# Squares of the second and the final norm summed over channel tiles by GpSimd, one statistics matmul a chunk

### What is the reference?

```python
def _rmsnorm(x, g):
    y = x * lax.rsqrt(jnp.mean(x * x, axis=-1, keepdims=True) + RMS_EPS)
    return y * g
...
x = x + gt1 * ((ga * y_a + gb * y_b) @ w_o)          # output projection, 1024 x 1024
h2 = _rmsnorm(x, norm2_g) * (1 + sc2) + sh2          # second norm
f_g, f_u = split(h2 @ w_gu)                          # 1024 x 5632
x = x + gt2 * ((silu(f_g) * f_u) @ w_down)           # 2816 x 1024
return _rmsnorm(x, final_g)                          # final norm
```

### Which lines change?

After each unit of the output projection and of the last down stage, ScalarE squares that tile into one of two float32 buffers, and GpSimd adds the eight squares of a chunk one after another: seven additions of 128x512 float32, the last with a bfloat16 result, in one of two buffers. The statistics group is one matmul on that sum. The output projection's units of chunk 0 now all come before those of chunk 1.

```diff
@@ -240,13 +240,11 @@
 
     def wo(r, after):
         if r == 0:
-            o = [(m, 0) for m in range(4)] + [(m, 1) for m in range(4)] + [(m, 0) for m in range(4, KD)]
-        elif r == 1:
-            o = [(m, 1) for m in range(4, KD)]
+            o = [(m, 0) for m in range(KD)]
         else:
             o = [(m, r) for m in range(KD)]
         for (m, rr) in o:
-            s.append(("wo", m, rr))
+            s.extend([("wo", m, rr), ("sq", "sq2", rr, m)])
             after()
 
     def nothing():
@@ -260,19 +258,18 @@
                 s.append(left.pop(0))
         return left, one
 
-    def pipeline(units, sq, st, ap):
+    def pipeline(units, st, ap):
         units(0, nothing)
-        s.append((sq, 0))
         units(1, nothing)
-        s.extend([(st, 0), (sq, 1)])
+        s.append((st, 0))
         for r in range(2, NR):
             left, one = appliers(ap, r - 2)
             units(r, one)
             while left:
                 one()
-            s.extend([(st, r - 1), (sq, r)])
-
-    pipeline(wo, "sq2", "st2", "h2")
+            s.append((st, r - 1))
+
+    pipeline(wo, "st2", "h2")
     gu(0, 0, 0)
     gu(0, 1, 0)
     s.extend([("h2", 2, k) for k in range(KD)])
@@ -321,10 +318,10 @@
 
     def last(r, after):
         for m in range(KD):
-            s.append(("dn", 3, m, r))
+            s.extend([("dn", 3, m, r), ("sq", "sqf", r, m)])
             after()
 
-    pipeline(last, "sqf", "stf", "out")
+    pipeline(last, "stf", "out")
     s.extend([("out", 2, k) for k in range(KD)])
     s.append(("stf", 3))
     s.extend([("out", 3, k) for k in range(KD)])
@@ -356,7 +353,7 @@
     "d_wada00", "d_wada01", "d_wada10", "d_wada11", "d_wada20", "d_wada21", "d_wada30", "d_wada31",
     "d_bgc", "d_bg0", "d_bg1", "d_bg2", "d_gtc", "d_gt0", "d_gt1", "d_xr0", "d_xr1", "d_xr2", "d_xr3",
     "d_ot0", "d_ot1", "d_ot2", "d_ot3", "d_ot4", "d_ot5", "d_ot6", "d_ot7",
-    "zeroed", "csilu", "setup", "square_a", "square_d", "rstd", "xhat", "dot", "modul", "h_act", "h_dve", "h_pool",
+    "zeroed", "csilu", "setup", "square_a", "square_d", "added", "rstd", "xhat", "dot", "modul", "h_act", "h_dve", "h_pool",
     "sigm", "u_out", "stap", "conv_act", "conv_bf", "ln_act", "ln_dve", "s_out", "gcopy", "sc_dve", "sc_act",
     "gate_sig", "gate_dve", "mix_out", "bg_silu", "bg_dve", "x_out", "norm_dve", "silu_g", "ff_out", "gt_silu", "gt_dve", "o_tile",
 )
@@ -411,7 +408,7 @@
         cactH = f32ap(O_H1, 512)
         ringG = [f32ap(O_H1 + 2048, 256), f32ap(O_H2, 256), f32ap(O_H2 + 1024, 256)]
         modq = f32ap(O_H2 + 2048, 96)
-        sq2 = [bfap(O_N2SQ + i * 1024, TU) for i in range(8)]
+        sqx, total, totalb = ring32(O_N2SQ, 2), f32ap(O_N2SQ + 4096, TU), [bfap(O_N2SQ + 6144 + i * 1024, TU) for i in range(2)]
         rstdn, tmpn = ring32(O_N2, 2), ring32(O_N2 + 4096, 2)
         cactF, ringF, modh2 = f32ap(O_CF, 1024), ring32(O_CF + 4096, 2), f32ap(O_CF + 8192, 16)
         abuf = [bfap(O_AB + g * 24576, 6 * S) for g in range(2)]
@@ -574,9 +571,8 @@
 
             def stat(name, src, r):
                 out = take(6, (name, r))
-                for k in range(KD):
-                    w.wait_ge(*at(src, r, k))
-                group(out, [(ones_d, sq2[k]) for k in range(KD)], (name, r))
+                w.wait_ge(*at(src, r))
+                group(out, [(ones_d, totalb[r % 2])], (name, r))
 
             def gu(g, j, r):
                 i = 11 + j // 2
@@ -619,9 +615,9 @@
                 elif kind == "wo":
                     wo(*a)
                 elif kind == "st2":
-                    stat("st2", "sq2", *a)
+                    stat("st2", "total_sq2", *a)
                 elif kind == "stf":
-                    stat("stf", "sqf", *a)
+                    stat("stf", "total_sqf", *a)
                 elif kind == "gu":
                     gu(*a)
                 elif kind == "dn":
@@ -634,8 +630,8 @@
         @block.scalar
         def _(e):
             w = Waits(e, sems)
-            n_glu, n_sc, n_gu = {"i": 0}, {"i": 0}, {"i": 0}
-            old_u, old_acc, old_ff, old_cv = {}, {}, {}, {}
+            n_glu, n_sc, n_gu, n_sq = {"i": 0}, {"i": 0}, {"i": 0}, {"i": 0}
+            old_u, old_acc, old_ff, old_cv, old_sq = {}, {}, {}, {}, {}
 
             def sq1_tile(k, r):
                 w.wait_ge(*at("x", r, k // 4))
@@ -759,12 +755,15 @@
                 e.activation(out=gsb[1], in_=psum("gb", m, r), func=AF.Sigmoid, bias=vcol(C_BGATE + 8 + m)).then_inc(
                     *sig_of("gate_sig", ("sgb", m, r), ("freed", "gb", m, r)))
 
-            def squares(name, x_key, mm_old, r):
-                for k in range(KD):
-                    w.wait_ge(*at(*x_key, k, r))
-                    if mm_old:
-                        w.wait_ge(*at(*mm_old))
-                    e.activation(out=sq2[k], in_=xk(k, r), func=AF.Square).then_inc(*sig_of("square_a", (name, r, k)))
+            def square(name, r, k):
+
+                i = n_sq["i"] % 2
+                n_sq["i"] += 1
+                w.wait_ge(*(at("xwo", k, r) if name == "sq2" else at("xdn", 3, k, r)))
+                if i in old_sq:
+                    w.wait_ge(*at("added", *old_sq[i]))
+                old_sq[i] = (name, r, k) if k > 0 else (name, r, 1)
+                e.activation(out=sqx[i], in_=xk(k, r), func=AF.Square).then_inc(*sig_of("square_a", (name, r, k)))
 
             def rstd_n(name, r, old):
                 w.wait_ge(*at("mm_" + name, r))
@@ -827,8 +826,8 @@
                     bg_silu(*a)
                 elif kind == "gate":
                     gate(*a)
-                elif kind == "sq2":
-                    squares("sq2", ("xwo",), ("mm_st2", a[0] - 1) if a[0] else None, a[0])
+                elif kind == "sq":
+                    square(*a)
                 elif kind == "st2":
                     rstd_n("st2", a[0], ("xn", a[0] - 2, 7) if a[0] > 1 else None)
                 elif kind == "h2":
@@ -837,8 +836,6 @@
                     gu(*a)
                 elif kind == "gt_c":
                     gt_c()
-                elif kind == "sqf":
-                    squares("sqf", ("xdn", 3), ("mm_stf", a[0] - 1) if a[0] else None, a[0])
                 elif kind == "stf":
                     rstd_n("stf", a[0], ("ot", a[0] - 2, 7) if a[0] > 1 else None)
 
@@ -1202,6 +1199,25 @@
                 e.tensor_scalar(out=hk(k, r), in0=xstk(k, r), scalar1=gm[:, k:k + 1], scalar2=mod[:, k:k + 1],
                                 op0=ALU.mult, op1=ALU.add).then_inc(*sig_of("h_pool", ("h1", r, k)))
 
+            def add(name, r, k):
+
+                i = k % 2
+                w.wait_ge(*at(name, r, k))
+                if k == 1:
+                    w.wait_ge(*at(name, r, 0))
+                    if r > 0 or name == "sqf":
+                        w.wait_ge(*(at("total_" + name, r - 1) if r else at("total_sq2", 3)))
+                    e.tensor_tensor(out=total, in0=sqx[0], in1=sqx[1], op=ALU.add).then_inc(*sig_of("added", ("added", name, r, 1)))
+                elif k < KD - 1:
+                    w.wait_ge(*at("added", name, r, k - 1))
+                    e.tensor_tensor(out=total, in0=total, in1=sqx[i], op=ALU.add).then_inc(*sig_of("added", ("added", name, r, k)))
+                else:
+                    w.wait_ge(*at("added", name, r, k - 1))
+                    if r > 1:
+                        w.wait_ge(*at("mm_st2" if name == "sq2" else "mm_stf", r - 2))
+                    e.tensor_tensor(out=totalb[r % 2], in0=total, in1=sqx[i], op=ALU.add).then_inc(
+                        *sig_of("added", ("added", name, r, k), ("total_" + name, r)))
+
             def cvp_zero(j):
                 if j > 1:
                     w.wait_ge(*at("v", j - 2, 3))
@@ -1218,6 +1234,8 @@
                 elif kind == "h1":
                     h1_tile(1, a[0])
                     h1_tile(5, a[0])
+                elif kind == "sq" and a[2] > 0:
+                    add(*a)
                 elif kind == "sc_g" and a[1] == 0:
                     cvp_zero(a[0])
                 elif kind == "load":
```

### What does the profiler show before the change?

How to read it: one execution, slowest core, us unless ns; L and a number is a source line. 1 busy time by engine, 2 the same in 40 slices (tenths; PEclk the granted TensorE clock), 3 DMA queues, 4 the chain that set the end, 5 groups by cost and what they waited for, 6 DMA issues and landing times.

```text
span 965.4 us, 13393 instructions; the slowest of 8 cores (953.9 to 965.4 us)
## 1 busy us (share of the span) xinstructions
PE 894.6 (93%) x4416; PEld 398.9 (41%) x4416; DVE 490.8 (51%) x876; ACT 292.6 (30%) x437; POOL 38.3 (4%) x67
## 2 busy tenths in 40 slices
PE   1578989999899999999998999999999999999993
PEld 0133434444344344444443444444444444444441
DVE  2835735667765566755764232381114521135576
ACT  2444465646322322224662111101110011100252
POOL 0421010000000000000000000000000000000000
PEclk9589989999999999999999999999999999999997
DMA  8964466552456464262411433131122211110036
GB/s 268 289 172 131 90 134 119 109 117 53 110 161 200 150 194 115 83 128 64 81 29 41 102 77 66 17 71 33 33 44 44 43 33 33 34 33 1 1 121 228
DMA packets 39810, 92.98 MB, mean 96 GB/s; under 512 B 4416, under 2 KB 25152, under 8 KB 35392
## 3 DMA queue, kind: packets, MB, share of 16 engines
q1 hardware_dynamic: 34704, 60.57, 20.6%
q0 software_dynamic: 5040, 31.57, 18.4%
HBM read 106.78 MB, written 8.39 MB: 119 GB/s over the span
## 4 chain that ended last, share of the span: by engine, by line
PE 76%; DMA 11%; DVE 5%; issue 3%; ACT 3%; SPq 1%; POOL 1%; DVEq 0%; ACTq 0%; POOLq 0%
PE ps L475 74%; DMA arena<-wada 7%; PE ps L527 2%; DMA arena<-w 2%; DVE arena L874 1%; DMA arena<-xc 1%; SPq L1248 1%; DVE ps L992 1%; DMA arena<-cb 1%; DVE arena L943 0%; ACT arena L767 0%; POOL arena L1175 0%; DVE arena L1103 0%; DVE arena L947 0%; SPq L1240 0%
## 5 line engine op out<-in xcount | busy, mean ns | idle before, releaser
L475 PE MATMUL ps<-arena 128*128 128x512 bf16 x3840 | 848.3, 384 | 53.5 <-DVE arena L856 16.2
L475 PEld LDWEIGHTS ps<-arena 128*128 128x128 bf16 x3840 | 378.4, 99 | 521.9 <-issue 81.5
L1064 DVE TENSOR_TENSOR arena<-ps,arena 128x512 bf16<-128x512 f32 x88 | 60.7, 691 | 225.2 <-PE ps L475 210.8
L793 ACT ACTIVATE arena<-ps 128x512 f32<-128x512 f32 x88 | 52.2, 596 | 294.1 <-PE ps L475 294.0
L1090 DVE SCALAR_TENSOR_TENSOR arena<-ps,arena 128x512 f32<-128x512 f32 x128 | 96.0, 750 | 50.0 <-PE ps L475 46.6
L992 DVE SCALAR_TENSOR_TENSOR ps<-arena 128x256 f32<-128x256 f32 x96 | 41.5, 432 | 31.0 <-DMA arena<-wada 24.9
L767 ACT ACTIVATE arena<-arena 128x512 bf16<-128x512 f32 x64 | 35.6, 617 | 66.7 <-DVE arena L1090 49.4
L754 ACT ACTIVATE arena<-ps,arena 128x512 f32<-128x512 f32 x32 | 22.0, 687 | 66.8 <-PE ps L475 43.5
L759 ACT ACTIVATE arena<-ps,arena 128x512 f32<-128x512 f32 x32 | 22.0, 687 | 49.3 <-PE ps L475 46.5
L1033 DVE SCALAR_TENSOR_TENSOR arena<-ps,arena 128x512 f32<-128x512 f32 x32 | 24.0, 749 | 19.0 <-PE ps L475 18.8
L1170 POOL DMA_DIRECT2D arena<-w x22 | 11.7, 534 | 539.7 <-PE ps L475 470.4
(11 more groups left out here) (71 smaller groups left out, 347.8 us busy)
## 6 DMA issues: line engine op xcount, KB each, us to landing
arena<-w POOLq DMA_DIRECT2D x22, 1024.0 KB, 8.6
arena<-wada SPq DMA_DIRECT2D x96, 128.0 KB, 3.1
arena<-arena SPq DMA_DIRECT2D x64, 130.0 KB, 2.9
arena<-xc SPq DMA_DIRECT2D x8, 1024.0 KB, 9.8
arena<-wada SPq DMA_DIRECT2D x16, 512.0 KB, 16.7
arena<-xc SPq DMA_DIRECT2D x4, 2048.0 KB, 9.2
outT<-arena SPq DMA_DIRECT2D x32, 256.0 KB, 2.5
arena<-wd POOLq DMA_DIRECT2D x8, 768.0 KB, 7.4
```

The costliest lines, as they stand in the source:

```text
L475: mm = e.matmul(out, lhsT=lt, rhs=rh, start=(i == 0), stop=(i == n - 1))
L793: e.activation(out=sg[i], in_=psum("gg", j, r), func=AF.Silu).then_inc(*sig_of("silu_g", ("sg", j, r), ("freed", "gg", j, r)))
L1064: e.tensor_tensor(out=tile(abuf[g % 2], j - FGROUPS[g][0], r), in0=psum("gv", j, r), in1=sg[i], op=ALU.mult).then_inc(*sig_of("ff_out", (" ...
```

### What were the times without the change?

| | before |
|---|---|
| time, median of 3 runs | 966.18 us (965.33 to 967.29) |
| the profiled execution | 966.97 us |
| span of its slowest core (core 0) | 965.4 us |
| spans of the eight cores | 953.9 to 965.4 us |
| TensorE busy | 894.6 us (93%), 4416 matmuls |
| VectorE (DVE) busy | 490.8 us (51%) |
| ScalarE (ACT) busy | 292.6 us (30%), of it the 64 squares (L767) 35.6 us |
| GpSimd (POOL) busy | 38.3 us (4%) |
| chain that ended last, by engine | PE 76%, DMA 11%, DVE 5%, issue 3%, ACT 3% |

### What was expected?

The prediction took TensorE to set the pace around the change. From 966.2 us it took 9.1 (matmuls) and 4.0 (end), added 3.2 (late weights) and 3.5 (additions): 959.8 us, range 954 to 967 us.

### Faster or slower?

Slower: a run takes 1.7% more time than it did.

The changed kernel takes 983.75 us against 966.73 us for the kernel before on the same chip; the ratio is 1.0167 (95% interval 1.0147 to 1.0187). The prediction said 959.8 us, in a range of 954 to 967 us. (The medians leave in one disturbed run of the changed kernel, at 1032.86 us; the ratio leaves it out.)

The account below looks back on a forecast made before the run.

Parts of the forecast that it names:

- Additions, 3.5 us: Chunks 2 and 3, last stage: GpSimd additions and final scalings excluding each other cost some 7 us; held even, half counted.
- 56 matmuls fewer, of which 42 were to give 9.1 us: Six of eight statistics groups, between units with TensorE busy: seven matmuls fewer each, at 0.216 us, saves 9.1 us.
- The end, 4.0 us: Final norm: chunk 3's scalings begin where chunk 2's end, about 953.3 instead of 957.34 us, saving 4.0 us.
- The output weights' second half, late by 3.2 us: Output projection, chunk 0 after four units: weights land at 427.7 us, leaving TensorE idle about 3.2 us.
- The way to end slower, about 970 us: Last 16 units: whole exclusion, additions nearer 1.7 us, GpSimd's lag of about 1 us a unit reaches the end.

### Why was the prediction wrong?

The main cause: GpSimd's additions. With everything of the change but the additions (the statistics then hold one channel tile of eight) the kernel took 968.52 us, as long as the kernel before (ratio 0.9996); with them 983.75 us (ratio 1.0167). They cost 6.2 us between the issue of the output weights and that of the first down weights (128.6 against 122.4 us) and 7.8 us in the last down stage (94.1 against 86.4 us). Most of this is an exclusion: an addition that reads two tiles in the arena, the kernel's block of SBUF, and a VectorE operation with two arena inputs do not run at once. The final scaling took 1.6 us beside an addition and 0.74 us alone; with the reciprocal root left in PSUM and all additions in place it took 0.74 us, and the last stage fell from 94.1 to 89.0 us. In the second norm the same step, with the gate vector's dot products moved out of the way, took the stretch from 128.6 to 120.7 us, an upper bound for the exclusion's share there, since the moved dot products had been VectorE's work in it too; TensorE's wait of 5.4 us for normalised tiles, which in the changed kernel ended 12 us before the first of these dot products, was gone with it. Even so the kernel with both roots in PSUM stayed slower than the kernel before (ratio 1.0111): the moved dot products cost it 8.5 us further on, in the stretch up to the last down weights (326.2 against 317.7 us). The remaining 2.6 us of the last stage go with the additions' pace: 1.41 us from one to the next in a chunk against 1.30 us a unit, with ScalarE's squares and roots waiting behind them: VectorE's two waits for a root grew by 2.7 us together.

Point by point:

- **Additions, 3.5 us.** This is the step that failed: the prediction saw the exclusion between an addition and a final scaling, held it even, counted half of 7 us (its own product, 16 x 0.4, is 6.4 us), and only in the last stage. The runs showed 14 us in the two stretches. The price of an addition was near (1.06 us assumed, 1.27 us measured without a meeting). In the last stage the exclusion was whole and cost 5.2 us, with the 2.6 us of the pace beside it. What was missed altogether is the second norm. In chunks 2 and 3 of the output projection VectorE does two updates, two multiplications and a conversion for every two units; beside the additions this took 4.88 us (469.41 to 474.29 us), where TensorE needs 3.46 us for two units, so chunk 1's tiles were late and TensorE stood 5.4 us before the gate-up units. The Trainium skill states the exclusion outright ("SBUF — State Buffer", section "SBUF: two separate sides": the port pair is an exclusive lock, taken by whichever starts first, against a VectorE operation in a two-port mode or, where GpSimd reads SBUF, with two SBUF inputs). The trace agrees: 1.62 us with two arena inputs, 0.74 us beside the same additions with one operand in PSUM. The conversion, which has only one arena input, also rose from 0.49 to 1.30 us; whether it runs in such a two-port mode no trace here shows.
- **56 matmuls fewer, of which 42 were to give 9.1 us.** Also too high. In the second norm the difference between the kernel before with only the new order of the units and the whole change without its additions is 4.5 us (126.98 - 122.44) for the 28 matmuls there, against 6.0 us counted; these are medians of cores that waited for the weights from 1.1 to 4.3 us. In the last stage the matmuls saved gave nothing (86.1 us before, 86.4 us without additions): VectorE, with two operations of 0.66 us a unit, already set the pace there. The prediction wrote that VectorE is full in that stage and still credited TensorE's time.
- **The end, 4.0 us, by scaling chunk 3 right behind chunk 2.** Right for VectorE: the two last chunks are scaled in one run, and from the last update to the end of the last scaling it took 13.74 us in the median core instead of 18.05 us (13.78 us without the additions). Too high for the kernel: the span ended 4.8 us behind the last scaling instead of 3.0 us, and the median core gained 1.7 us with the additions and 2.3 us without; only the slowest cores without additions gained some 4 us.
- **The output weights' second half, late by 3.2 us.** Right in the wait, which was 3.19 us on the slowest core; that it fits so closely is partly luck, for the eight cores waited from 2.1 to 3.9 us. The cost was larger on the slowest cores: with the new order alone the stretch grew by 3.3 us in the median and by 7.0 us on the slowest core. There TensorE waited 4.34 us, the granted clock was 0.73 in the 10 us behind the wait, a mix of its levels of 1.2 and 2.4 GHz, and the next unit took 3.68 us instead of 1.73 us.
- **The way to end slower, about 970 us: a whole exclusion and GpSimd lagging 1 us a unit over the last 16 units.** It named the right mechanism in the wrong size (additions of 1.7 us; 1.27 us measured) and in one stage only.

In the median core the misses on the additions (10.5 us), the matmuls (4.6 us) and the end (2.3 us) are 17.4 of the 24 us between 959.8 and 983.75 us. Most of the rest is the opening and the distance from the median core to the slowest.

What stays open: the opening, which the change leaves as it was, was 2.5 us longer in the median core of the profiled execution, and its slowest core had the longest opening of all, 424.1 us against at most 417.2 us before. On that core and one other the granted clock from 100 to 250 us was 0.89, against 0.98 to 1.00 on the six other cores of that execution and on all eight before. In the five other kernels, which leave the opening as it is too, the median lay between 411.3 and 414.0 us and the longest between 416.7 and 421.1 us, so chance is likely; it was not settled. And the change without additions gains 3.3 us in the medians of the stretches behind the opening, but did not come out faster: on the slowest core of its profiled execution the end was 4.0 us shorter and the opening 3.9 us longer. Whether its opening is longer by chance was not settled either.

### What carries over to other kernels?

Before moving elementwise work to an idle GpSimd, look at what VectorE does in the same stretch: if it is near full with operations that read two SBUF tiles, the idle engine is not free, and an addition of 1.27 us can take 0.9 us from VectorE each time it comes first. An operand that ScalarE writes can stay in PSUM; that alone brought the final scaling back to 0.74 us here, with no edit to the additions, and gave back 5.2 of the 7.8 us that they cost in that stage. And a stage in which two engines are equally full gives nothing back when only one of them is relieved.

### What was not expected of the hardware?

The cost of the exclusion depends on the phase. The same number of additions on the kernel before, released by the updates instead of by the squares, stretched the final scaling from 0.745 to 0.793 us in the mean, against 0.948 us in the change, and the kernel by 0.15%, with an interval that holds no change at all. The conversion in the second norm was stretched in both alike, from 0.49 to 0.78 and 0.79 us. An addition of a tile to itself took 1.04 us, of two different tiles 1.27 us. The Trainium skill ("GPSIMD Engine Reference", section "Elementwise — side-by-side cycle accounting") gives 4497 ns for an addition of 2048 elements; a quarter of it, 1.12 us, is an estimate from that page for 512, and the 1.27 us measured here is 0.15 us above it.
